# Writing out the feed-forward loop, and waiting for constants once a layer

## Chip, core and metric

The kernel runs as one program on one core of a Trainium2 chip. The metric is device time in microseconds from the start to the end of the launch. The time before is the median of three runs; beside it stands one further execution that the hardware profiler recorded.

## What is computed

One inference step of a two-layer encoder over 1024 prompt tokens and 64 streamed tokens (T = 1088 columns), model width 1024. Cut to what matters here:

```python
for l in range(DEPTH):                                   # DEPTH = 2
    h = rms_norm(x, ln_mix[l])
    qa, ka, va, la, qb, kb, vb = project_heads(h, w_in[l], b_f[l])
    o = concat([fox_attention(...), sliding_window_attention(...)])
    x = x + o @ w_out[l]
    x = x + cross_attend(rms_norm(x, ln_mem[l]), w_mq[l], mk, mv, w_mo[l])
    h = rms_norm(x, ln_ffn[l])                           # the feed-forward part
    gate, val = split(h @ w_up[l])                       # 1024 -> 2 x 2816
    conv = b_conv + sum_j w_conv[j] * gp[:, j:j + S]     # causal, width 3, on the gate branch
    x = x + (silu(conv) * val) @ w_down[l]               # 2816 -> 1024
```

The same is done for the streamed tokens, with their caches; all new keys, values and conv states are outputs too.

## The kernel before

Everything lies feature-major: 128 features on the partitions, 1088 token columns along the free axis, in chunks of 384, 384 and 320. Each fp32 operand is split into a high and a low fp32r part, and a product is three matmuls (high by high, low by high, high by low): `WH` and `WL` hold the weights, `HH` and `HL` the normed input, `G0H`/`G0L` and `G1H`/`G1L` the gated values.

Weights come as slabs of 128 x 512. SyncE loads slab n into slot n % 4 of `RAW` (`load`), GpSimd splits it into `WH` and `WL` (`split`, two instructions, lines 613 and 615). GpSimd may overwrite a slot when TensorE has signalled that slab n - 4 is used (`w_used`), and TensorE waits for `w_ready`. These two programs are already written out slab by slab.

TensorE, ScalarE and VectorE each have a program of their own, written with a `Place` object that counts how often every buffer and semaphore was used, so that each wait knows its value. A projection (`project`) is 72 matmuls on two slabs, a down product (`down`) is eight output tiles of 18 matmuls on four slabs. PSUM results are taken out by VectorE (line 1686 adds them to the residual `XT`; lines 1837 to 1860 do the convolution and the gate), ScalarE does the SiLU and the high parts.

A layer's attention runs in steps. In each step TensorE makes scores, VectorE adds the bias and takes the row minimum in one instruction (line 1652, after line 1636 for the windowed kind), ScalarE takes the exponential, VectorE makes a diagonal `DG` of reciprocals (lines 1612, 1614), TensorE transposes the probabilities with it in groups of up to four tiles (`transposes`), ScalarE and VectorE take the groups out as `PTH` and `PTL`, and TensorE multiplies them with the values. Values are transposed by `value_tiles` in the same way. Before each group of transposes TensorE waits for `g_free` (the group's PSUM bank), before each minimum VectorE waits for `full` (the scores) and, from the fourth step on, for `p_used`. All of these waits go through `wait_apart`, which puts a wait for a semaphore of the start-up constants (`const_ok`, `memset_ok`) ahead of the real one.

In the program that the chip runs, an instruction carries one wait itself, the first in program order; further waits are separate semaphore instructions of the engine's sequencer ahead of it. So in `wait_apart` the constant's wait sits on the matmul or the minimum, and the real wait sits in a sequencer instruction.

The feed-forward part has 22 feature tiles in pairs. The first pair's `up` (or `gates`) stands ahead; then `repeat` runs `mixer` for five turns, two pairs in a turn: `up` of the next pair (four projections) and `mix_down` of the previous one. `repeat` makes a real loop on the engine, with a branch back at its end (four times in five turns), and every wait value and every column index in it is computed in registers from the turn. The last pair's `mix_down` follows. TensorE's loop body has 864 matmuls.

Of the kernel before, what the change touches and what calls it, by code (L numbers as in the profile page):

```python
# [7 lines left out]

# [1 line left out]

# [1 line left out]

# [17 lines left out]
FT = FF // 128  # L32
# [25 lines left out]
class Place:  # L58
# [5 lines left out]

    def __init__(self):
        self.n = dict.fromkeys(self.KINDS, 0)
        self.loops = []

    def at(self, kind, more=0, scale=1):
        value = self.n[kind] * scale + more  # L70
        for turn, per in self.loops:
            if per[kind]:
                value = turn * (per[kind] * scale) + value
        return value

    def bank_set(self):
        return self.n["use"] % 2

    def set_count(self, more=0):
        value = self.n["use"] // 2 + more  # L80
        for turn, per in self.loops:
            if per["use"]:
                value = turn * (per["use"] // 2) + value
        return value

    def uses_of(self, s, more=0):

        value = (self.n["use"] + 1 - s) // 2 + more
        for turn, per in self.loops:
            if per["use"]:  # L90
                value = turn * (per["use"] // 2) + value
        return value

    def add(self, kind, k=1):
        self.n[kind] += k


class Silent:


    def __getattr__(self, name):
        return lambda *a, **k: self

    @contextmanager
    def Fori(self, a, b):
        yield 0


def repeat(eng, place, turns, body):

    before = dict(place.n)
    body(Silent(), 0)
    per = {k: place.n[k] - before[k] for k in before}
    assert per["use"] % 2 == 0 and per["group"] % 2 == 0 and per["slab"] % 4 == 0, per
    place.n = dict(before)
    with eng.Fori(0, turns) as turn:
        place.loops.append((turn, per))
        body(eng, turn)
        place.loops.pop()
    place.n = {k: before[k] + turns * per[k] for k in before}  # L120


def wait_apart(eng, constant, value, waits):


    held = [(s, v if isinstance(v, int) else eng.to_reg(v)) for s, v in waits]
    eng.wait_ge(constant, value)
    for s, v in held:
        eng.wait_ge(s, v)
    for _, v in held:  # L130
        if not isinstance(v, int) and not isinstance(eng, Silent):
            eng.free_register(v)


def slab_places():
# [84 lines left out]
def encoder_step(nc, xT, memT, slabs, layer_c, final_c, clogf, swa_tail_k, swa_tail_v,  # L220
                 o_y, o_fk, o_fv, o_lf, o_sk, o_sv, o_mk, o_mv, o_cv, o_tk, o_tv):
    ctx = ExitStack()
    with ctx:
# [110 lines left out]
        q, k = np.arange(128)[:, None], np.arange(256)[None, :]  # L334
# [288 lines left out]
        def _(pe0):  # L623
# [235 lines left out]
            def value_tiles(pe, src, tiles_of, rows_of, filled):  # L859

                pe.wait_ge(*filled)
                for tiles in tiles_of:
                    wait_apart(pe, const_ok, 5, [(g_free, place.at("group", 1))])
                    b = 6 + place.n["group"] % 2
                    for j, tile in enumerate(tiles):
                        rows = rows_of(tile)
                        mm(pe, PS[0:rows, b * 512 + j * 128:b * 512 + (j + 1) * 128],
                           src[:, tile * 128:tile * 128 + rows], ident[:], start=True, stop=True)
                    signal(g_full, now=True)
                    place.add("group")  # L870
# [69 lines left out]
            def transposes(pe, st, s):  # L940

                pe.wait_ge(p_ready, place.at("step", s + 1))
                for tiles in st["groups"]:
                    wait_apart(pe, const_ok, 5, [(g_free, place.at("group", 1))])
                    b = 6 + place.n["group"] % 2
                    for j, (col, rows) in enumerate(tiles):
                        mm(pe, PS[0:rows, b * 512 + j * 128:b * 512 + (j + 1) * 128],
                           probs(st, s % 3, col, col + rows), DG[:, s % 2, head_of(st, col), :], start=True, stop=True)
                    signal(g_full, now=True)
                    held_groups.append(place.at("group", 3))  # L950
                    place.add("group")
                signal(p_used)
# [74 lines left out]
            def layer(pe, l):  # L1027
                project(pe, "f", HH, HL, CH, fresh=0)
                place.add("ntile", KT)
                project_late(pe, ("k", 0))  # L1030

                project(pe, ("q", 0), HH, HL, CH)
                own = project(pe, ("v", 0), HH, HL, CH)
                for pair in range(PAIRS):
                    if pair == 0:
                        hooks = {0: lambda: value_hook(pe, own)}
                        if l == 0:
                            hooks[1] = lambda: mem_stat(pe)
                    else:
                        hooks = {2: lambda: value_hook(pe, (third_free, place.at("third", 1)))}  # L1040
                    attention(pe, fox_steps(pair), fox_fill(pair), hooks)
                    if pair == 1:
                        pe.wait_ge(o_free, place.at("step", 1))
                        down(pe, G_ROWS, [("out", 0, 0), ("out", 0, 1)])

                project(pe, ("wq", 1), HH, HL, CH)
                project(pe, ("wq", 2), HH, HL, CH)
                own = project(pe, "wv", HH, HL, CH)
                project(pe, ("wq", 3), HH, HL, CH)
                pe.wait_ge(o_free, place.at("step", 1))  # L1050
                attention(pe, swa_steps(), swa_fill(), {-1: lambda: value_hook(pe, own)})

                place.add("ntile", KT)
                value_tiles(pe, RX, MEMORY_GROUPS, lambda tile: 128, (third_free, place.at("third", 1)))
                pe.wait_ge(o_free, place.at("step", 1))
                down(pe, G_ROWS, [("out", 3, 0), ("out", 3, 1)])

                project(pe, ("mq", 0), HH, HL, CH, fresh=0)
                place.add("ntile", KT)
                project_late(pe, ("mq", 1))  # L1060
                attention(pe, mem_steps(), mem_fill(), {})
                pe.wait_ge(o_free, place.at("step", 1))
                down(pe, MEM_ROWS[2:], [("mo", 1, 0), ("mo", 1, 1)])

                def up(pe, f, fresh=None):
                    for r in range(2):
                        project(pe, ("gate", f + r), HH, HL, CH, fresh if r == 0 else None)
                        if r == 0 and fresh is not None:
                            place.add("ntile", KT)
                            project_late(pe, ("val", f))  # L1070
                        else:
                            project(pe, ("val", f + r), HH, HL, CH)

                def mix_down(pe, b, g):
                    pe.wait_ge(glu_ready, place.at("glu", 2))
                    down(pe, [(GH[b][:, r, :], GL[b][:, r, :]) for r in range(2)], [("down", g)] * 2)
                    place.add("glu", 2)

                up(pe, 0, fresh=0)
                def mixer(pe, turn):  # L1080
                    g0 = HALVES[place.n["slab"] % LAYER_SLABS][0][1] // 2
                    for b in range(2):
                        g = g0 + b
                        up(pe, 2 * g)
                        mix_down(pe, b, g - 1)

                repeat(pe, place, (FT // 2 - 1) // 2, mixer)
                mix_down(pe, 0, FT // 2 - 1)
                place.add("layer")

# [18 lines left out]
        def _(act0):  # L1109
# [170 lines left out]
            def layer(act, l):  # L1280
# [168 lines left out]
                        gates(act, turn * 4 + 2 * (b + 1), 1 - b)  # L1449
                        down(act)  # L1450

                repeat(act, place, (FT // 2 - 1) // 2, mixer)
                act.dma_start(o_cv[l], CO[:]).then_inc(co_out, 16)
                if l < DEPTH - 1:
                    down(act, LCS[:, l + 1, C_MIX:C_MIX + KT])
# [13 lines left out]
        def _(dve0):  # L1469
# [126 lines left out]
            def attention(dve, steps, fill, before, hooks):  # L1596
# [25 lines left out]
                for s in range(n + 3):  # L1622
                    if s < n:
# [6 lines left out]
                            waits.append((bias_in, place.at("bias", 0, 64)))  # L1630
                        if s >= 3:
                            waits.append((p_used, place.at("step", s + 1)))
                        wait_apart(dve, memset_ok, 4, waits)
                        if st["kind"] == "swa":
                            sinks = PW[:, s % 3, :].rearrange("p (h n) -> p h n", h=2)[:, :, 256]
                            dve.tensor_copy(sinks, NSK[:, 2 * st["pair"]:2 * st["pair"] + 2])  # L1636
# [3 lines left out]
                        for j, (where, c, p, m, bias, start, _) in enumerate(st["pieces"]):  # L1640
                            if where == "set":
                                src, sig = PS[:, o + c:o + c + m], free[place.bank_set()]
                            else:
                                g = (6 + place.n["group"] % 2) * 512

                                wait_apart(dve, memset_ok, 4, [(g_full, place.at("group", 1)),
                                                               (free[place.bank_set()], place.set_count(2))])
                                src, sig = PS[:, g:g + m], g_free
                                place.add("group")
                            half_max = st["kind"] == "fox_s" and j == 0  # L1650
# [76 lines left out]
            def layer(dve, l):  # L1727
# [140 lines left out]
                def mixer(dve, turn):  # L1868
                    for b in range(2):
                        gates(dve, turn * 4 + 2 * (b + 1), 1 - b)  # L1870
                        down(dve)

                repeat(dve, place, (FT // 2 - 1) // 2, mixer)
                if l < DEPTH - 1:
                    down(dve, LCS[:, l + 1, C_MIX:C_MIX + KT])
                else:
# [164 lines left out]
```

## Time and profile before

| | |
|---|---|
| Median of 3 runs | 3662.82 us (3659.05 to 3664.21) |
| Profiled execution, its time | 3655.24 us |
| Its span, first to last instruction | 3653.4 us |
| TensorE matmul busy | 3391.1 us, 93% |
| VectorE busy | 1879.3 us, 51% |
| GpSimd busy | 1201.9 us, 33% |
| ScalarE busy | 835.7 us, 23% |
| Mean granted TensorE clock | 0.968 of 2.4 GHz |

An engine's busy time counts its work instructions alone; waits, register operations and branches are not in it. Idle time in brackets stands with the instruction that ended it, and with the instruction that the profile takes for the releaser. "issue" is time in which an engine waited for nothing that the profile shows.

### The profile page before, as it was taken

What the parts mean: (1) busy time and instruction counts of PE and PEld (TensorE: products, weight loads), DVE (VectorE), ACT (ScalarE), POOL (GpSimd) and SP (SyncE); (2) the same over time, 40 slices, a digit from 0 to 9 for tenths busy, and PEclk for the clock granted to TensorE, in tenths of its full rate; (3) what the DMA queues carried; (4) which work ended last, traced back from release to release, by engine and by line L of the source; (5) the groups of instructions that cost most, each with busy time, mean ns of one, the idle gap of its engine ahead of it and who ended that gap; (6) DMA issues with size and microseconds to landing.
All of it is one profiled execution on the core that took longest, in us unless ns stands there. A gap on an engine that the chain in (4) does not pass through costs nothing. (4 is left out here: it accounts for less than half of the span.)

```text
span 3653.4 us, 52717 instructions
## 1 busy us (share of the span) xinstructions
PE 3391.1 (93%) x21112; PEld 3257.3 (89%) x21112; DVE 1879.3 (51%) x3464; ACT 835.7 (23%) x1872; POOL 1201.9 (33%) x976
## 2 busy tenths in 40 slices
PE   6999997889999999999989999979989999999997
PEld 6988897778889999999978988878888999999997
DVE  5443444777664444443644443457766443444345
ACT  4331231434320000000232322224443100000001
POOL 4113112433343333333432122124233333333331
PEclk9999998999999999999999999988999999999998
DMA  4112112111111111111121111111111111111111
GB/s 145 39 43 58 42 37 64 56 43 39 30 41 44 43 45 44 44 46 45 41 70 51 39 42 59 46 43 61 44 35 32 41 44 44 44 44 44 45 44 63
DMA packets 85396, 175.65 MB, mean 48 GB/s; under 512 B 10416, under 2 KB 13744, under 8 KB 84752
## 3 DMA queue, kind: packets, MB, share of 16 engines
q1 hardware_dynamic: 71968, 132.90, 12.8%
q10 hardware_dynamic: 13184, 39.23, 3.7%
q8 instruction: 186, 3.05, 0.4%
q14 instruction: 58, 0.48, 0.0%
HBM read 150.36 MB, written 16.29 MB: 46 GB/s over the span
## 5 line engine op out<-in xcount | busy, mean ns | idle before, releaser
L613 POOL TENSOR_TENSOR WH<-RAW,zero 128x512 fp32r<-128x512 f32 x484 | 544.9, 1126 | 2366.1 <-PE PS L633 2353.6
L633 PE MATMUL PS<-HH,WH 128*128 128x384 f32 (+1 forms) x3312 | 872.0, 336 | 101.3 <-POOL WL L615 19.5
L633 PE MATMUL PS<-HL,WH 128*128 128x384 f32 (+1 forms) x3312 | 853.3, 330 | 0.0
L633 PE MATMUL PS<-HH,WL 128*128 128x384 f32 (+1 forms) x3312 | 852.6, 329 | 0.0
L633 PEld LDWEIGHTS PS<-HH,WH 128*128 128x128 f32 x3312 | 592.8, 190 | 123.4 <-POOL WL L615 22.5
L615 POOL TENSOR_TENSOR WL<-RAW,WH 128x512 fp32r<-128x512 f32 x484 | 661.4, 1367 | 37.9
L633 PEld LDWEIGHTS PS<-HL,WH 128*128 128x128 f32 x3312 | 595.4, 190 | 0.0
L633 PEld LDWEIGHTS PS<-HH,WL 128*128 128x128 f32 x3312 | 592.8, 189 | 0.0
L1686 DVE TENSOR_TENSOR XT<-PS,XT 128x320 f32<-128x320 f32 x448 | 303.3, 719 | 269.5 <-PE PS L633 269.3
L633 PE MATMUL PS<-G0H,WH 128*128 128x384 f32 (+1 forms) x960 | 288.1, 349 | 45.4 <-DVE XT L1530 29.4
L1115 ACT ACTIVATE PTH<-PS 128x512 fp32r<-128x512 f32 (+4 forms) x320 | 165.5, 520 | 681.3 <-PE PS L633 680.2
L633 PE MATMUL PS<-G0L,WH 128*128 128x384 f32 (+1 forms) x960 | 274.0, 334 | 0.0
L633 PE MATMUL PS<-G0H,WL 128*128 128x384 f32 (+1 forms) x960 | 273.7, 333 | 0.0
L633 PEld LDWEIGHTS PS<-G0H,WH 128*128 128x128 f32 x960 | 176.1, 192 | 65.9 <-DVE XT L1530 40.0
L1502 DVE TENSOR_TENSOR PTL<-PS,PTH 128x512 fp32r<-128x512 f32 (+4 forms) x320 | 186.5, 589 | 85.6 <-ACT PTH L1115 82.3
L1837 DVE TENSOR_TENSOR GP<-PS,R 128x256 f32<-128x256 f32 x44 | 18.7, 425 | 409.4 <-PE PS L633 399.0
L1115 ACT ACTIVATE CO<-GP 128x2 f32 (+1 forms) x88 | 13.6, 201 | 902.1 <-DVE GP L1841 902.1
L633 PE MATMUL PS<-PTH,VH 128*128 128x128 f32 (+2 forms) x712 | 204.0, 286 | 6.8 <-DVE G0L L1502 4.5
L633 PE MATMUL PS<-PTL,VH 128*128 128x128 f32 (+2 forms) x712 | 200.7, 282 | 0.0
L633 PE MATMUL PS<-PTH,VL 128*128 128x128 f32 (+2 forms) x712 | 200.5, 282 | 0.0
L633 PEld LDWEIGHTS PS<-G0L,WH 128*128 128x128 f32 x960 | 181.8, 194 | 0.0
L633 PEld LDWEIGHTS PS<-G0H,WL 128*128 128x128 f32 x960 | 180.4, 193 | 0.0
(249 smaller groups left out, 5087.9 us busy)
## 6 DMA issues: line engine op xcount, KB each, us to landing
RAW<-in_slabs SPq DMA_DIRECT2D x484, 256.0 KB, 2.7
XR<-decays ACTq DMA_DIRECT2D x16, 512.0 KB, 5.8
XT<-in_xT SPq DMA_DIRECT2D x8, 544.0 KB, 8.1
XR<-decays ACTq DMA_DIRECT2D x16, 272.0 KB, 7.0
out_fk<-T ACTq DMA_DIRECT2D x8, 544.0 KB, 2.7
out_fv<-T ACTq DMA_DIRECT2D x8, 544.0 KB, 2.8
out_y<-YT ACTq DMA_DIRECT2D x8, 544.0 KB, 3.2
RX<-ST ACTq DMA_DIRECT2D x16, 136.0 KB, 2.4
```

The lines of the kernel that those rows point to most:

```text
L613: pool.tensor_tensor(WH[:, s, :], RAW[:, s, :], zero[:, 0:1].to_broadcast([128, HALF]), ALU.add).then_inc(w_hi, 1)
L615: pool.tensor_tensor(WL[:, s, :], RAW[:, s, :], WH[:, s, :].bitcast(F32), ALU.subtract).then_inc(w_ready, 1)
L633: ins = pe.matmul(*a, **k)
L1115: return act.activation(out, in_, ACT.Copy)
L1502: ins = dve.tensor_tensor(out, in_, high.bitcast(F32), ALU.subtract)
L1686: over_tile(place, lambda src, a, b: dve.tensor_tensor(like(XT[:, m, :], a, b), src, like(XT[:, m, :], a, b), ALU.add), last_reader=True)
L1837: dve.tensor_tensor(GP[:, r, 770:2 + SEQ], PS[:, THIRD:THIRD + SEQ - 768], R[:, 768:SEQ], ALU.mult)
```

## The change

The three `repeat` calls become Python loops, so that the five turns are written out in each program with plain numbers in their waits and addresses; `repeat`, `Silent` and the loop terms in `Place` go. The constant's wait in front of every group of transposes and every minimum goes as well: TensorE gets one `wait_ge(const_ok, 5)` in each layer, ahead of the loop over pairs, and VectorE none beyond the one at its start.

```diff
-def wait_apart(eng, constant, value, waits):
-    held = [(s, v if isinstance(v, int) else eng.to_reg(v)) for s, v in waits]
-    eng.wait_ge(constant, value)
-    for s, v in held:
-        eng.wait_ge(s, v)
...
@@ value_tiles and transposes (TensorE)
-                    wait_apart(pe, const_ok, 5, [(g_free, place.at("group", 1))])
+                    pe.wait_ge(g_free, place.at("group", 1))
...
@@ layer (TensorE)
                 own = project(pe, ("v", 0), HH, HL, CH)
+                pe.wait_ge(const_ok, 5)
                 for pair in range(PAIRS):
...
-                repeat(pe, place, (FT // 2 - 1) // 2, mixer)
+                for turn in range((FT // 2 - 1) // 2):
+                    mixer(pe, turn)
...
@@ layer (ScalarE)
-                repeat(act, place, (FT // 2 - 1) // 2, mixer)
+                for turn in range((FT // 2 - 1) // 2):
+                    mixer(act, turn)
...
@@ attention (VectorE)
-                        wait_apart(dve, memset_ok, 4, waits)
+                        for produced in waits:
+                            dve.wait_ge(*produced)
...
-                                wait_apart(dve, memset_ok, 4, [(g_full, place.at("group", 1)),
-                                                               (free[place.bank_set()], place.set_count(2))])
+                                dve.wait_ge(g_full, place.at("group", 1))
+                                dve.wait_ge(free[place.bank_set()], place.set_count(2))
...
@@ layer (VectorE)
-                repeat(dve, place, (FT // 2 - 1) // 2, mixer)
+                for turn in range((FT // 2 - 1) // 2):
+                    mixer(dve, turn)
```

## Rows read from the trace of the kernel before

**Rows 1.** Busy time by stretch: layer 1's feed-forward, layer 2's attention and part of its feed-forward.

```profile
core 0: us, PE busy (x) PEld busy (x) DVE busy (x) ACT busy (x) POOL busy (x), PEclk, DMA share, GB/s
1400.00:1820.00 420.00, 415.44 (x2494) 414.22 (x2493) 198.98 (x256) 42.86 (x75) 162.18 (x137) 1.00 0.16 44
2200.00:2600.00 400.00, 354.17 (x2304) 325.18 (x2303) 222.91 (x562) 119.19 (x339) 118.38 (x96) 0.92 0.18 52
3000.00:3200.00 200.00, 196.84 (x1183) 196.27 (x1182) 85.48 (x112) 13.64 (x30) 77.16 (x66) 1.00 0.16 43
```

**Rows 2.** The chain that ended last, last 800 us: start, us, what.

```profile
2851.99 165.85 PE PS L633 x987
...
3020.76 142.46 PE PS L633 x855
...
3164.47 1.28 POOL WL L615
3165.75 0.67 issue
3166.41 142.46 PE PS L633 x855
...
3459.01 167.79 PE PS L633 x1008
```

**Rows 3.** TensorE in order of time at the branches back; in brackets the idle time.

```profile
3018.66 0.66 PE L633 MATMUL PS<-G1H,WL 128*128 128x384 f32 x3
3020.76 0.61 PE L633 MATMUL PS<-HH,WH 128*128 128x384 f32 x2 [1.44 <-POOL WL L615]
...
3312.18 0.61 PE L633 MATMUL PS<-HH,WH 128*128 128x384 f32 x2 [1.84 <-POOL WL L615]
...
3459.01 0.61 PE L633 MATMUL PS<-HH,WH 128*128 128x384 f32 x2 [1.34 <-POOL WL L615]
```

**Rows 4.** TensorE at the same place in the middle of a turn.

```profile
2946.75 0.66 PE L633 MATMUL PS<-G0H,WL 128*128 128x384 f32 x3
2947.26 0.51 PE L633 MATMUL PS<-HH,WH 128*128 128x384 f32 x2
```

**Rows 5.** GpSimd in order of time, in the middle of a turn and at a branch.

```profile
2946.06 1.04 POOL L613 TENSOR_TENSOR WH<-RAW,zero 128x512 fp32r<-128x512 f32 x1 [7.13 <-PE PS L633]
...
3017.97 1.04 POOL L613 TENSOR_TENSOR WH<-RAW,zero 128x512 fp32r<-128x512 f32 x1 [7.21 <-PE PS L633]
```

**Rows 6.** Short stretches after the branch at 3312.18, and one whole turn.

```profile
3020.76:3164.60 143.84, 143.84 (x864) 143.64 (x864) 63.10 (x82) 10.92 (x24) 55.00 (x48) 1.00 0.16 45
...
3314.00:3316.00 2.00, 2.00 (x8) 2.00 (x8) 0.00 (x0) 0.00 (x0) 1.16 (x1) 0.50 0.04 10
```

**Rows 7.** VectorE and ScalarE in order of time after the branch at 3020.76.

```profile
3033.02 0.43 DVE L1837 TENSOR_TENSOR GP<-PS,R 128x256 f32<-128x256 f32 x1 [12.30 <-PE PS L633]
...
3034.57 0.31 ACT L1115 ACTIVATE CO<-GP 128x2 f32 x2 [36.39 <-DVE GP L1841]
```

**Rows 8.** DMA queues over three turns, 3020.76 to 3457.6: packets, MB, share.

```profile
q8 instruction: 27, 0.44, 0.4%
```

**Rows 9.** What TensorE waited for: us in total, times, longest.

```profile
PE PS L633 <- POOL WL L615: 23.1, 14, 1.8
...
PE PS L633 <- DVE PTL L1502: 4.2, 6, 0.7
```

**Rows 10.** The chain in layer 2's attention: start, us, what.

```profile
2271.30 0.14 issue
...
2499.57 0.04 issue
...
2585.32 1.36 POOL WL L615
2586.67 0.04 issue
```

**Rows 11.** What VectorE waited for: us in total, times, longest.

```profile
DVE PR L1652 <- PE PS L633: 90.2, 54, 5.0
...
DVE PW L1652 <- PE PS L633: 23.6, 20, 3.8
...
DVE PW L1636 <- PE PS L633: 9.3, 4, 2.5
```

**Rows 12.** TensorE's longest idle time in front of a value transpose.

```profile
614.51 2.24 PE L633 MATMUL PS<-ident_r,T 128*128 128x128 f32 x8 [6.63 <-DVE VL L1502]
```

More of the change, by code:

```diff
@@ L11 @@
-from contextlib import ExitStack, contextmanager
+from contextlib import ExitStack
 import numpy as np
@@ L66, in __init__ @@
         self.n = dict.fromkeys(self.KINDS, 0)
-        self.loops = []
     def at(self, kind, more=0, scale=1):
[L70 to L74, printed above, removed]
+        return self.n[kind] * scale + more
     def bank_set(self):
@@ L79, in set_count @@
     def set_count(self, more=0):
[L80 to L84, printed above, removed]
-    def uses_of(self, s, more=0):
[L88 to L92, printed above, removed]
+        return self.n["use"] // 2 + more
+    def uses_of(self, s, more=0):
+        return (self.n["use"] + 1 - s) // 2 + more
     def add(self, kind, k=1):
         self.n[kind] += k
[L98 to L120, printed above, removed]
-def wait_apart(eng, constant, value, waits):
-    held = [(s, v if isinstance(v, int) else eng.to_reg(v)) for s, v in waits]
-    eng.wait_ge(constant, value)
-    for s, v in held:
-        eng.wait_ge(s, v)
-    for _, v in held:
-        if not isinstance(v, int) and not isinstance(eng, Silent):
-            eng.free_register(v)
 def slab_places():
@@ L943, in transposes @@
                 for tiles in st["groups"]:
-                    wait_apart(pe, const_ok, 5, [(g_free, place.at("group", 1))])
+                    pe.wait_ge(g_free, place.at("group", 1))
                     b = 6 + place.n["group"] % 2
```

## The prediction

> **What bounds the kernel now.** I read the busy time by stretch first. In the feed-forward stretches TensorE is at work for 98 to 99% of the time at a granted clock of 1.00, and no other engine is over half busy [rows 1]. There only what keeps TensorE from its next matmul counts. In the attention stretches it is at 89%, the granted clock is 0.92, and TensorE and VectorE wait for each other in turn. Next the chain that ended last: from 2852 us on it is TensorE alone, in pieces of 142 to 168 us, broken at regular places [rows 2]. The reader should see that the breaks are one loop turn apart (3020.76, 3166.41, 3312.18, 3459.01), not one pair of feature tiles apart, although a turn holds two pairs with the same instructions.
>
> The order of time shows the break. At 3020.76 TensorE had been idle for 1.44 us [rows 3]. The same transition in the middle of a turn, from the last group of a down product to the first matmul of a gate projection, has none: 2947.26 follows 2946.75 by 0.51 us [rows 4]. The profile names GpSimd's `WL` as the releaser. I don't believe it, for two reasons. GpSimd starts the same split at the same place of both transitions: 1.20 us ahead of TensorE's next matmul in the middle of a turn (2947.26 - 2946.06), 2.79 us ahead at the branch (3020.76 - 3017.97) [rows 3 to 5]. In the middle TensorE starts while that split still runs, so it needs an earlier slab; by the order of slots the split under way is for slab N + 2 and TensorE starts N. And where TensorE truly waits for a split, it starts 0.04 us after it [rows 10], while at 3166.41 it starts 0.67 us after [rows 2]. What is left, and what happens only here, is the branch.
>
> **Term 1: the branches back on TensorE go.** Five turns have four branches back, two layers make eight. In the three rows shown and the five others like them the idle time is 1.44, 1.72, 1.84 and 1.34 us in layer 2, 1.73, 1.55, 1.45 and 1.79 us in layer 1: 12.9 us; three of the eight are shown [rows 3], and all are among the 14 waits for `WL` [rows 9]. The idle figure leaves out what a matmul's modelled end overlaps, so I take starts: from 3018.66 the next start should come 0.51 us later as in [rows 4], at 3019.17, and comes at 3020.76, 1.59 us late, which is 0.15 us more than the idle time. Eight times that: 12.9 + 8 x 0.15 = 14.1 us. A check from elsewhere: a turn's matmuls take 143.8 us [rows 6], and the turn from 3020.76 to 3166.41 takes 145.65, so 1.8 us are outside them.
>
> One turn is longer than the rest: 3312.18 to 3459.01 is 146.83 us. Behind the branch with the longest idle time, 1.84 us, the granted clock fell to 0.50, the 1.2 GHz level [rows 6], and that turn lost 146.83 - 143.8 - 1.49 = 1.5 us to it (1.49 being its closing branch, 1.34 + 0.15). In layer 2's other turns and behind the other seven branches the clock stayed at 1.00. With no idle time there, this goes too. Term 1 is 14.1 + 1.5 = 15.6 us.
>
> [...]
>
> Nine packets of 16 KB a turn is what the loop fetches now. So the loop body does not stay on the core: it is fetched anew each turn. Written out, the program on TensorE is longer, but it is fetched no more than now, and inside a turn the fetch costs TensorE nothing, since 864 matmuls run with 143.84 of 143.84 us busy [rows 6]. That is why I price the longer program at nothing. If that cover were gone, a hundredth of a turn would be 1.4 us, ten turns 14 us.
>
> **Term 2: branches and registers on the other engines.** After the branch VectorE waits 12.30 us for TensorE's gate result and ScalarE 36.39 us for VectorE [rows 7]. A branch stall like TensorE's hides in that: nothing. The register operations in front of waits hide behind TensorE's own queue of matmuls, as rows 4 shows at a place with such waits: nothing.
>
> **Term 3: the constant's wait on TensorE.** The first wait stays on the instruction, the rest are sequencer instructions. For the second and later groups of a step the real wait, `g_free`, thus moves from the sequencer onto the matmul. The rows give a price: on the chain TensorE starts 0.14 us after VectorE where the real wait was in the sequencer (2271.30, a value transpose released by `VL`), and 0.04 us after where the matmul carried it (2499.57, released by `DG`) [rows 10]. So 0.10 us for each such wait that TensorE really stands in. Those are 12 value groups (the longest idle time among them is the one of [rows 12]) and 6 groups released by `PTL` [rows 9]; I leave out six more value waits in front of a step's first group, where `p_ready` keeps the matmul's place. 18 x 0.10 = 1.8 us, all on the path because TensorE is idle in them, and those after 2243 us are on the chain. The bound below is nothing, above 24 x 0.10 = 2.4. For every other group the wait is over when TensorE gets there: nothing.
>
> **Term 4: the constant's wait on VectorE.** Here `full` comes first after the change, moves onto the minimum, and `p_used` remains in the sequencer. VectorE stands in `full` 54 + 20 + 4 = 78 times [rows 11]. At 0.10 us each that is 7.8 us if all of it reached the end, and nothing if TensorE is ahead everywhere. When VectorE waits for scores, TensorE usually has other work between the scores and the transposes. On the chain from 2243 to 2830 us I find seven steps from TensorE to a minimum or to the copy in front of it; 0.7 us in 587, so 0.7 us for a layer's windowed and memory attention, 1.4 for both. I take 1.4, and 7.8 as the bound.
>
> **Term 5: the one wait that is added.** TensorE's `wait_ge(const_ok, 5)` stands ahead of each layer's first scores, and behind it are the claim, the slabs of cached keys and all the scores. The masks it waits for are made at 40 us, the first scores come after 60 us. At 0.10 us for a sequencer wait it costs at most 0.2 us, and the queued matmuls hide it: nothing.
>
> **Sum.** 15.6 + 1.8 + 1.4 = 18.8 us. The profiled execution would go from 3655.24 us (span 3653.4, 1.8 us around it) to 3636.4. It lies 7.6 us below the median of the runs, so the median should go from 3662.82 to **3644.0 us**, 0.51% faster. About 0.2% (7.3 us) is what a measurement of this kernel can tell from no change.
>
> **The rivals.** (a) The releaser that the profile names is right: GpSimd's split holds TensorE at the turn's start for a reason that I misread, and the branch only coincides. For it: eight rows say so. Against it: [rows 4, 5], and the idle times vary by 0.50 us where waits for the same program should repeat. Then terms 3 and 4 remain: 3662.8 - 3.2 = 3659.6 us, no change.
>
> (b) The attention answers more than I take: all 78 of VectorE's waits reach the end, 7.8 in place of 1.4. 3637.6 us.
>
> (c) The written-out form brings its own stalls. In `project` the bank's wait comes first and sits on the matmul, so `w_ready` becomes a sequencer wait at six places for each pair, 120 in all. If the sequencer stood in each until the split was done, the matmuls behind would not be queued, and each start would cost 0.10 us, or up to a branch's 1.6 where the queue ran dry. It decides (slower by 0.2%) at 26.1 us, 18.8 + 7.3, that is 0.22 us at each of 120. Against it: GpSimd is finished long before, as it idles 7 us at a time waiting for TensorE [rows 5], so the wait is over when the sequencer reads it. With 0.25 us at each, 30 us, it gives 3674 us.
>
> (d) The clock. Attention runs at 0.92 [rows 1], and one drop to half cost 1.5 us. Steps shifted by tenths of a microsecond may fall on other sides of a drop. Five drops more or fewer are 7.5 us: 3636 or 3651.
>
> **How the numbers follow.** My forecast with its own spread 0.68; (b) 0.08; (d) on the long side, still faster, 0.10; (a) or another way for the gain to be lost 0.09; (c) or any slower outcome 0.05. The range has to hold 0.8: forecast, (b) short of its end, and (d) on either side give 3634 to 3655. Faster 0.86, same 0.09, slower 0.05.
>
> **What would show it.** In the profile after, the chain through each feed-forward part is one unbroken TensorE piece, no idle time of 1.3 to 1.9 us stands in front of a gate projection, and the group of waits for `WL` falls from 14 to 6 (about 10 us). The instruction packets of queue 8 fall by one or two for each branch. A value transpose starts 0.04 us after `VL` in place of 0.14. If idle times remain every 144 us, (a) is right; if short ones appear at every projection, (c) is; if the feed-forward part gains 15 us and the total less, the attention stretches and their granted clock say why.

## The result, and the profile after

The changed kernel takes 3635.18 us (median of four, 3632.42 to 3637.07) against 3661.03 us for the kernel before beside it. The ratio is 0.9929, 95% interval 0.9913 to 0.9945: 0.7% faster, where 0.5% and 3644.0 us were forecast. The profiled executions differ by 22.8 us (span 3653.4 to 3630.6).

The page of the changed kernel, its span, the granted clock by slices, and queue 8, which fetches TensorE's instructions (186 packets with TensorE's loop, before and in e4; 168 without it, in e3, whose other engines keep their loops, and here):

```profile
span 3630.6 us, 51285 instructions
...
PEclk9999998999999999999999999989999999999998
...
q8 instruction: 168, 2.75, 0.3%
```

The chain that ended last, each feed-forward part of the changed kernel (start, us, what):

```profile
1046.51 753.78 PE PS L582 x4524
...
2838.14 765.85 PE PS L582 x4596
```

One piece of 766 us stands where four breaks were [rows 2]. TensorE in order of time at the end of layer 2's first turn, the place that was late in [rows 3]:

```profile
3004.79 0.66 PE L582 MATMUL PS<-G1H,WL 128*128 128x384 f32 x3
3005.29 0.51 PE L582 MATMUL PS<-HH,WH 128*128 128x384 f32 x2
```

GpSimd in order of time at that place:

```profile
3004.10 1.04 POOL L562 TENSOR_TENSOR WH<-RAW,zero 128x512 fp32r<-128x512 f32 x1 [7.21 <-PE PS L582]
3005.22 1.30 POOL L564 TENSOR_TENSOR WL<-RAW,WH 128x512 fp32r<-128x512 f32 x1
```

TensorE's next matmul comes 0.50 us after the last group's start, and 1.19 us after GpSimd began the split that the profile had named as the releaser. The second half of that split, `WL`, ends at 3006.52, 1.23 us after TensorE's start.

TensorE's waits for `VL`, the low parts of the values, in the kernel before (us in total, times, longest):

```profile
PE PS L633 <- DVE VL L1502: 25.0, 16, 6.6
```

What TensorE and VectorE waited for in the changed kernel:

```profile
PE PS L582 <- DVE VL L1454: 23.5, 16, 6.2
...
PE PS L582 <- POOL WL L564: 10.3, 6, 1.8
...
PE PS L582 <- DVE PTL L1454: 3.6, 6, 0.6
```

```profile
DVE PR L1605 <- PE PS L582: 94.0, 58, 4.8
...
DVE PW L1605 <- PE PS L582: 21.8, 21, 3.7
DVE PW L1589 <- PE PS L582: 19.1, 19, 2.4
```

The waits for `WL` fell from 14 to 6, exactly the eight [rows 9]. Those for `PTL` fell by 0.6 us in six, those for `VL` by 1.5 us in 16, which is about the 0.10 us each that was priced. VectorE's stand about as they did [rows 11]; what had been "issue" ahead of line 1636 (11.9 us in 24 times) is now put down to TensorE, ahead of line 1589.

Where each wait stands is in the records too. No work instruction of the kernel before (48536) or after waits for more than one semaphore; a further wait stands in a record of the sequencer (`EVENT_SEMAPHORE`), ahead of the instruction. A matmul's wait is on the record of its weight load. The records of `wait_apart` in the kernel before are those of line 129, on TensorE and on VectorE (duration in ns, least, median and most):

```profile
L129 PEldq EVENT_SEMAPHORE  x356: 51/51/51, 85.5 to 2786.0; - x178
L129 DVEq EVENT_SEMAPHORE  x228: 21/302/4754, 84.2 to 2773.9; - x114
```

Of TensorE's 356, 128 hold `g_free` alone, and the weight load behind carries `const_ok`; the other 228 hold both, and the weight load carries the wait that the program has ahead of them, as `p_ready` at a step's first group. In e2 and in the changed kernel the 128 records are gone and the weight load carries `g_free`; the 228 remain and hold `g_free` alone. On VectorE 218 instructions carried `memset_ok` and now carry `full` (210) or `g_full` (8), each time the first wait of the program. The pages count the same: 52717 instructions before and 52561 in e2, 156 fewer, which is 128 + 30 records of lines of `wait_apart`, less two for TensorE's added wait.

Where the 22.8 us of the two profiled executions lie can be read from four starts on TensorE, the start of each feed-forward part and a fixed point at its end (a start in layer 1's last down product, and the mean product behind layer 2's). Before and, below it, after:

```profile
1047.02 0.64 PE L633 MATMUL PS<-HH,WH 128*128 128x320 f32 x1 [4.33 <-DVE YY L1859]
1820.30 0.42 PE L633 MATMUL PS<-G0H,WH 128*128 128x320 f32 x1 [1.52 <-DVE XT L1686]
2851.99 0.41 PE L633 MATMUL PS<-HH,WH 128*128 128x320 f32 x1 [4.34 <-DVE YY L1859]
3633.29 1.27 PE L633 MATMUL PS<-QH,mean_r 128*128 128x384 f32 x3 [6.51 <-DVE QL L1502]
```

```profile
1046.51 0.63 PE L582 MATMUL PS<-HH,WH 128*128 128x320 f32 x1 [4.32 <-DVE YY L1812]
1812.15 0.41 PE L582 MATMUL PS<-G0H,WH 128*128 128x320 f32 x1 [1.50 <-DVE XT L1639]
2838.14 0.63 PE L582 MATMUL PS<-HH,WH 128*128 128x320 f32 x1 [4.33 <-DVE YY L1812]
3610.49 1.27 PE L582 MATMUL PS<-QH,mean_r 128*128 128x384 f32 x3 [6.51 <-DVE QL L1454]
```

Up to the first line 0.5 us; layer 1's feed-forward part 773.28 to 765.64, 7.6 us; layer 2's attention 1031.69 to 1025.99, 5.7 us; layer 2's feed-forward part 781.30 to 772.35, 9.0 us. Layer 1's attention gained almost nothing and layer 2's nearly 6, from the same code. That is the first hint that the attention's share is not the change's alone.

### The profile page after: what moved, and what is told of

The parts are those of the page before. It is cut to its first block, busy times and chain, and to the rows that moved or that the text cites. A ratio compares the mean times of both kernels' runs of the same rounds, so it can differ in the third digit from the quotient of the medians.

```text
span 3630.6 us, 51285 instructions
## 1 busy us (share of the span) xinstructions
PE 3379.3 (93%) x21112; PEld 3247.8 (89%) x21112; DVE 1893.9 (52%) x3464; ACT 835.6 (23%) x1872; POOL 1199.0 (33%) x976
## 4 chain that ended last, share of the span: by engine, by line
PE 82%; DVE 11%; ACT 4%; issue 2%; POOL 0%; DMA 0%; ACTq 0%; DVEq 0%; SPq 0%; POOLq 0%
PE PS L582 82%; DVE ACC L1524 2%; DVE HL L1516 1%; DVE PW L1605 1%; DVE XT L1639 1%; DVE XT L1482 1%; DVE QL L1454 1%; ACT HH L1066 1%; ACT QH L1066 0%; ACT PW L1189 0%; DVE QSL L1509 0%; DVE T L1477 0%; DVE DG L1566 0%; DVE PW L1589 0%; DVE QSH L1509 0%
## 5 line engine op out<-in xcount | busy, mean ns | idle before, releaser
L1066 ACT ACTIVATE CO<-GP 128x2 f32<-128x2 f32 x88 | 13.1, 195 | 882.6 <-DVE GP L1794 882.6
```

The source lines that it names most:

```text
L1066: return act.activation(out, in_, ACT.Copy)
```

## The experiments

Eleven runs were made, two of them the change once more, in three groups, each group on one chip with the kernel before beside it. The theories: **A**, the eight branches back on TensorE make the gain and the waits add little; **B**, the branches cost more in an ordinary execution than in the profiled one; **C**, the waits carry the 7 us that the forecast lacked; later **D**, the parts add up, and **E**, they help each other.

### 1. All loops written out, waits as before (e1_loops_all)

```diff
-                repeat(pe, place, (FT // 2 - 1) // 2, mixer)     # and the same for act and dve
+                for turn in range((FT // 2 - 1) // 2):
+                    mixer(pe, turn)
```

> All three loops are written out, the constants' waits stay as before. Theory A (the eight branches back on TensorE set the gain, the waits add 3 us): 16 to 17 us faster than before (ratio 0.9955), and the two feed-forward parts as long as in the changed kernel (765.6 and 772.4 us). Theory B (the branches cost more in an ordinary execution than in the profiled one, because a stall of TensorE often lets the clock fall as it did behind one of the eight): 20 to 24 us faster. Theory C (the 7 us by which the change gained more than forecast came from the waits in attention): 16 us faster here and 10 us in the run that removes the waits alone.

Measured: 3641.07 against 3656.55 us, ratio 0.9965 (0.9951 to 0.9979). The feed-forward parts are 765.62 and 772.24 us, those of the changed kernel within 0.2 us. So they owe nothing to the waits. B's ratio is left out by the interval.

### 2. Waits alone, loops kept (e2_waits_all)

The edit is the change without its three loop hunks.

> The loops stay, the constants' waits go as in the change. Theory A: 2 to 3 us faster (ratio 0.9992), at the edge of what can be told. Theory B: 2 to 3 us. Theory C: 9 to 10 us faster (ratio 0.9973). In the profile, value transposes start 0.04 us after VectorE in place of 0.14.

Measured: ratio 1.0001 (0.9991 to 1.0011). The feed-forward parts are 773.10 and 779.86 us. C is out: alone, the waits give nothing that can be measured. In the profile TensorE's waits for `VL` and `PTL` are 23.5 and 3.6 us (25.0 and 4.2 before), as in the changed kernel, so the shorter starts are there.

### 3 and 4. Which engine's loop (e3_loop_pe, e4_loops_act_dve)

The loop hunks for TensorE alone, and for ScalarE and VectorE alone.

> Only TensorE's loop is written out; ScalarE and VectorE keep theirs, and the waits stay. Theory A and B: the same time as with all three loops written out, within 2 us, since those engines' branches fall into 12 and 36 us of idle time. Rival: VectorE's branch back or its register operations held TensorE, then most of the gain is missing here.

> Only ScalarE's and VectorE's loops are written out, TensorE keeps its loop. Theory A and B: no change against before, within 2 us, and the eight idle times of 1.3 to 1.9 us still stand in front of the gate projections. Rival (VectorE's loop is the cause): 14 us faster or more.

Measured: TensorE alone 0.9964 (0.9951 to 0.9977), with 765.81 and 772.27 us; the other two alone 1.0000 (0.9990 to 1.0011), with 772.76 and 779.69 us. The gain is TensorE's loop. Queue 8 has 168 instruction packets in the first kernel and 186 in the second. In the second kernel the rows of the waits and of VectorE behind a branch read as before:

```profile
PE PS L633 <- POOL WL L615: 22.5, 14, 2.0
```

```profile
3043.78 0.42 DVE L1838 TENSOR_TENSOR GP<-PS,R 128x256 f32<-128x256 f32 x1 [12.28 <-PE PS L633]
```

VectorE's idle time there was 12.30 us with its branch [rows 7] and is 12.28 without it. Whatever the branch took lay inside; the branch records of ScalarE and VectorE (before, line 116) last 0.04 to 0.07 us.

### 5. The change once more (a1_change_again)

> The changed kernel once more, on the chip of the two runs beside it. So far the loops alone gave a ratio of 0.9965 and the waits alone 1.0001, together 13 us, while the change gave 0.9929. If the parts add up, the change now gives 0.996 to 0.997; if the two parts help each other, 0.993 again.

Measured: 3635.65 against 3655.49 us, ratio 0.9942 (0.9927 to 0.9957). The interval holds the number for parts that help each other, and ends just short of the one for parts that add up.

### 6. Half of the branches (e7_half_pe)

```diff
-                repeat(pe, place, (FT // 2 - 1) // 2, mixer)
+                repeat(pe, place, 3, mixer)
+                for turn in range(2):
+                    mixer(pe, turn)
```

> ScalarE and VectorE written out; TensorE keeps a loop of three turns and has the last two written out, so four branches back are left in place of eight. Theory A (each branch costs its 1.8 us, whatever is in the loop): each feed-forward part 3.7 us longer than in the changed kernel (769.3 and 776.0 us), half of the gain. Rival (the loop as such costs, by its registers): 3/5 of it stays, 4.5 us.

Measured: ratio 0.9974 (0.9962 to 0.9987), feed-forward parts 769.56 and 776.37 us, 3.9 and 4.0 us above the changed kernel's with two branches in each. That is nearer to theory A's 3.7 than to the rival's 4.5. The chain of this kernel, layer 2: two breaks, then 455 us without one.

```profile
2849.98 165.85 PE PS L633 x987
...
3018.35 0.89 issue
3019.25 142.45 PE PS L633 x855
...
3164.23 0.47 issue
3164.70 455.16 PE PS L633 x2736
```

Its instruction queue lies between the two kernels, too: 186 packets with eight branches, 177 with four, 168 with none, 2.25 more for each branch.

```profile
q8 instruction: 177, 2.90, 0.3%
```

### 7. Branches to an instruction close by (e8_short_branch)

```diff
                 for turn in range((FT // 2 - 1) // 2):
                     mixer(pe, turn)
+                    with pe.Fori(0, 2):
+                        pass
```

> The changed kernel with an empty loop of two turns on TensorE behind each written-out turn: ten taken branches back, but to an instruction close by. If a taken branch as such holds TensorE, each feed-forward part is 9 us longer than in the changed kernel (five times 1.8). If it is the way back to a distant instruction that costs, it stays within 0.5 us of 765.6 and 772.3 us.

Measured: ratio 0.9941 (0.9927 to 0.9955), feed-forward parts 765.83 and 772.20 us, and the chain in layer 2 is one piece:

```profile
2845.57 765.71 PE PS L582 x4596
```

Ten taken branches, with their compare and register operation, cost nothing that shows on TensorE: the two parts are 0.19 us above and 0.15 us below the changed kernel's 765.64 and 772.35. There are 168 instruction packets, as without them. So it is not the branch as such. With experiment 6, where the stall follows the number of branches and not that of turns in the loop, it is not the loop's register work either; it is the way back over 864 matmuls of program.

### 8 to 11. Do the parts add up? (b1, b2, b3, b4)

The loops alone, the change, the loops with TensorE's wait hunk, and the loops with VectorE's, on one chip.

> All loops written out, waits as before; this time on the same chip as the whole change. The feed-forward parts give 15 us of the gain. Theory D (the parts add up, and what lies above 16 us in the change is the scatter of the clock's drops in attention): this run and the change differ by 1 to 2 us. Theory E (without the loops, removing the waits makes the clock drop more seldom): the change is 5 to 8 us faster than this run.

> The change. Theory D: ratio 0.9955 to 0.996, 1 to 2 us faster than with the loops alone. Theory E: ratio 0.994 again, 5 to 8 us faster than with the loops alone.

> Loops written out, and only TensorE's constant wait moved. Theory D: 1 us faster than the loops alone, as the value transposes of each pair start 0.10 us earlier. Theory E with TensorE as the place: as fast as the change.

> Loops written out, and only VectorE's constant wait gone. Theory D: within 1 us of the loops alone. Theory E with VectorE as the place (its minima start earlier by a moved wait): as fast as the change.

Measured, beside 3655.32 us for the kernel before:

| | median, us | ratio (95%) |
|---|---|---|
| loops alone (b1) | 3643.32 | 0.9963 (0.9950 to 0.9976) |
| the change (b2) | 3635.77 | 0.9950 (0.9936 to 0.9964) |
| loops, TensorE's waits (b3) | 3637.41 | 0.9953 (0.9940 to 0.9967) |
| loops, VectorE's waits (b4) | 3642.05 | 0.9967 (0.9955 to 0.9979) |

By medians the change is 7.6 us faster than the loops alone, TensorE's waits 5.9 and VectorE's 1.3, which is what theory E foretold with TensorE as its place. By intervals these four can't be told apart. All four have feed-forward parts of 765.7 to 765.8 and 772.2 to 772.4 us. Pooled over all chips, the kernels' means are (with the standard error): before 3656.4 (57 executions, 0.6), waits alone 3656.3 (12, 1.2), TensorE's loop written out but its waits as before (e1, e3, b1, b4) 3642.3 (26, 1.0), the change together with the one that adds short branches 3635.7 (21, 0.7). That favours theory E: 6.6 us between the last two, where the waits are worth under 1 us in the rows, and nothing alone. It mixes chips; on this last chip alone b1 and b4 have a mean of 3641.1 us (12) and the change 3636.1 (5), 5.0 us with a standard error of 2.2. It is an observation, not a mechanism.

What such microseconds are made of is in the windows. The granted clock of the second profiled execution of the change (a1_change_again), layer 1's attention, windows of 4 us:

```profile
500.00:504.00 4.00, 4.00 (x23) 0.88 0.00 0
504.00:508.00 4.00, 4.00 (x21) 0.50 0.00 0
508.00:512.00 4.00, 4.00 (x15) 0.50 0.00 0
512.00:516.00 4.00, 4.00 (x21) 0.50 0.00 0
516.00:520.00 4.00, 4.00 (x27) 0.91 0.02 4
```

The profile shows TensorE busy all the time, and the clock stood at 0.50 for about 14 us. The stretch between two waits that holds it takes 74.0 us in place of 67.7, 6.3 us more. There are six stretches of this kind in each profiled kernel. Before, it fell in one of them (layer 2, the second pair): 2014.68 to 2088.68 took 74.00 us, the same stretch of the changed kernel, 2006.77 to 2074.46, 67.69. This one drop is more than the 5.7 us that layer 2's attention seemed to gain. Over the nine profiled executions of kernels without short branches and other than the change there are eleven such drops, over three of the change one, and in the one with short branches (e8) none. With equal chances, one or none in those four executions would come about once in 13 times, so these counts alone don't show a difference. Nor are the drops all of the scatter: the profiled executions of b2 and e8 have none and span 3636.7 and 3637.9 us, against 3630.6 of the first one of the change.

All twelve drops begin at the same place, 35.6 to 35.7 us behind the stretch's first matmul, and last 13.7 us. In three of them (before, a1, b3), set beside a stretch of this kind without a drop, the matmuls start at the same distances up to that place, within 0.03 us. So the stretch's own work does not decide whether the clock drops. That the moment at which the stretch begins decides it would fit, and isn't shown.

## Why the prediction was right, point by point

**What bounds the kernel, and the releaser.** Right. The break was the loop's turn, and the row that names GpSimd was a coincidence: the split stands at the same place after the change and TensorE no longer waits for it. Of the 14 waits for `WL`, the six true ones are unchanged: TensorE starts 0.05 us after the split's end in each, before and after, where it started 0.30 to 0.79 us after it at the eight branches. Rival (a) is out.

**Term 1, 15.6 us.** Right in size, with one part that was luck. With the clock at 1.00, the feed-forward parts are 773.3, 773.1 and 772.8 us with four branches, and 765.6 to 765.8 without; 779.9 and 779.7, and 772.2 to 772.4. That is 7.4 + 7.5 = 14.9 us, 1.9 us for a branch, where I had 14.1 from the idle times. The 1.5 us for the clock's drop at 3312 us I charged as if it always came. The four profiled kernels with branches (before, e2, e4, e7) hold 28 of them, and it came behind one. The gain on average is therefore about 15 us, not 16.6 as the two profiles alone would say. As for the level itself, the starts behind that branch show it (before):

```profile
3314.09 0.84 PE L633 MATMUL PS<-HL,WH 128*128 128x384 f32 x2
3314.73 0.84 PE L633 MATMUL PS<-HH,WL 128*128 128x384 f32 x2
3315.37 0.47 PE L633 MATMUL PS<-HH,WH 128*128 128x320 f32 x1
```

Four matmuls of 384 columns in 1.28 us are 0.320 us each, 1.2 columns in a nanosecond; at a granted clock of 1.00, nine in 1.50 us (3318.31 to 3319.81) are 0.167 us each, 2.3 columns. The prediction's 1.2 GHz is the first rate with one column taken for one cycle, and the table's 2.4 GHz twice that; a frequency itself no run shows.

**What a branch costs.** The records of TensorE's branches, in the kernel before (line 116) and of the near ones in e8 (line 1039), with the least, median and longest duration in ns:

```profile
L116 PEldq COMPARE_BRANCH  x10: 83/3496/3826, 1212.0 to 3600.7; - x10
```

```profile
L1039 PEldq COMPARE_BRANCH  x20: 76/142/232, 1214.5 to 3585.6; - x20
```

The eight branches that go back last 3.35 to 3.83 us each (3.31 to 3.96 at all 28 of before, e2, e4 and e7), the two at the loops' ends, which go on, 0.08. The sequencer reaches a branch ahead of the last matmuls: the one at the end of layer 2's first turn begins at 3017.06 and ends at 3020.50, 0.26 us ahead of the matmul at 3020.76, and 1.59 us of its 3.44 reach TensorE. The twenty near ones in e8, ten of them taken, last 0.08 to 0.23 us and cost TensorE nothing that shows. The difference goes with the fetch: 2.25 instruction packets more for each distant branch (one or two were forecast), 9 packets a turn while looping [rows 8], and none more for near ones. The traces time the packets, too. The instruction queue of the kernel before, from 3018.00 to 3019.50:

```profile
q8 instruction: 1, 0.02, 4.2%
```

This packet starts at 3018.08, ahead of the last matmul before the branch, and takes 1.01 us; TensorE goes on at 3020.76, 1.67 us after it landed. It is so at all 28 branches of the four profiled kernels that have them (before, e2, e4, e7): a packet starts 0.3 to 1.0 us ahead of the last matmul's start and lands 1.60 to 1.78 us ahead of the next one's. In the changed kernel's feed-forward parts the packets come about every 21 us, wherever the program stands, and TensorE doesn't wait while one is under way (one starts at 3005.11, and the matmul at 3005.29 is on time). So the stall is tied to the fetch by its time as well as by its count. Of the 1.6 us between the landing and the next matmul the branch's record covers all but the last 0.26, at all 28; what the sequencer does in it no trace shows.

**The longer program, at nothing.** Right: 168 packets instead of 186, and 4596 matmuls without a break.

**Term 2, nothing.** Right (e4).

**Term 3, 1.8 us.** The price of 0.10 us was right, what reaches the end was overrated. The chain of the changed kernel:

```profile
2144.62 0.57 DVE VL L1454
2145.19 0.04 issue
2145.23 0.73 PE PS L582 x4
...
2146.40 0.44 DVE VL L1454
2146.84 0.14 issue
2146.97 3.09 PE PS L582 x26
```

The first is a value group whose weight load at 2145.23 now carries `g_free` itself, and it starts 0.04 us after `VL`; the second is a step's first group, with `p_ready` on the weight load and `g_free` in a sequencer record of 0.05 us at 2146.86, and it starts 0.14 us after. Both as foretold. But the group behind such a start takes longer. TensorE in order of time, loops alone (e1), then the change:

```profile
2001.44 0.40 PE L633 MATMUL PS<-DG,PR 128*64 128x128 f32 x2 [0.69 <-DVE PTL L1504]
2005.50 1.27 PE L633 MATMUL PS<-ident_r,T 128*128 128x128 f32 x8 [0.82 <-DVE VL L1504]
2007.21 2.02 PE L633 MATMUL PS<-DG,PR 128*128 128x128 f32 x16 [0.44 <-DVE VL L1504]
```

```profile
2001.03 0.43 PE L582 MATMUL PS<-DG,PR 128*64 128x128 f32 x2 [0.60 <-DVE PTL L1454]
2005.04 1.30 PE L582 MATMUL PS<-ident_r,T 128*128 128x128 f32 x8 [0.73 <-DVE VL L1454]
2006.77 2.02 PE L582 MATMUL PS<-DG,PR 128*128 128x128 f32 x16 [0.44 <-DVE VL L1454]
```

The idle times shrink by 0.09, the groups grow by 0.03. From the first to the third line it is 5.77 and 5.74 us. With the 0.09 us less in front of the first line, a pair gains about 0.12 us, and the six pairs of this kind 0.7 us, not 1.8.

**Term 4, 1.4 us.** Mis-sized: nothing could be found. The undisturbed attention stages of e1 and the change, start to first feed-forward line, 1046.68 and 1046.51 us, and between the feed-forward parts, 1026.27 and 1025.99 us, differ by 0.45 us together, which is terms 3 and 4 in one. Layer 2's attention without a drop takes 1026.32 us with all waits changed and the loops kept (e2), and 1026.19 with the loops written out and VectorE's waits changed (b4), as good as e1's 1026.27. That VectorE's earlier starts are absorbed by work that TensorE has in hand is my reading; no run shows it by itself. Terms 3 and 4 together were forecast at 3.2 us.

**Term 5, nothing.** No run has the added wait by itself. It is in the same attention stages, and so inside the 0.45 us.

**The sum and the rest.** By the rows the change is worth 14.9 + 0.5 = 15.4 us, where 18.8 were forecast. The timed executions give 25.9, 19.8 and 19.6 us on three occasions. The 25.9 rests on four executions of the kernel before with a mean of 3661.3 us, where the later 53 have means of 3654.5 to 3656.8 on their three chips. So the mechanism of term 1 is right, but that the forecast sum comes close to the later two gains is partly luck: terms 3 and 4 held 2.7 us that the rows don't show, and some 4 us of the timed gain come from nothing that the sum has. The measured 3635.18 us lies 1.2 us inside the fast end of the range. The difference between rows and times is of the size of rival (d), the clock in attention, which I had expected to go either way and of which a single drop proved to be 6.3 us, not 1.5. Rivals (b) and (c) are out: VectorE's waits gain nothing that can be measured, and no short idle times appeared at the projections. What stays open is why the timed executions with loops and waits changed together gain more than the rows give, and what decides whether the clock drops. No run here changes only the moment at which a stretch of attention begins, so that stays untested.

## What to carry to other kernels

When the engine that sets the end runs a loop whose body is long, look at the first instruction of each turn: a stall that came once a turn, and not at the same instructions inside the turn, was here the way back (1.9 us) and not the releaser that the row named. See whether an instruction packet of its own stands at each stall. Compare with the same transition elsewhere in the body before believing a releaser; the six true waits for a split ended here 0.05 us after it each time, the eight false ones 0.30 to 0.79 us after. Before a gain of a few tenths of a per cent is put down to an edit, compare stage by stage at the same granted clock, since one drop of the clock (6.3 us here) outweighs many small waits (0.10 us each).

## What was new of the hardware

A branch back on TensorE over 864 matmuls cost 1.9 us (7.4 to 7.5 us for four), although its fetch began 0.3 to 1.0 us ahead of the last matmul's start, and a near one nothing that shows (e8, feed-forward parts within 0.2 us); the distant ones' own records last 3.31 to 3.96 us, the near ones' 0.08 to 0.23. TensorE went on 1.60 to 1.78 us after the packet had landed. TensorE's granted clock fell to 0.50 for some 14 us in the middle of a stretch in which the profile shows the engine busy without a break (6.3 us lost), in some executions and not in others, in all twelve cases 35.6 to 35.7 us behind the stretch's first matmul, and it did so in the kernel before and in the changed one. A matmul whose weight load carries the wait started 0.04 us after VectorE's result, one whose wait stands in the sequencer 0.14 us after; of these 0.10 us the group of matmuls behind gave back 0.03.
